# A decoder trunk with expert retrieval: v rows dealt in turn to TensorE and VectorE, weights loaded in half chunks, the final norm moved

### Which function is being tuned?

```python
h = rmsnorm(x, g_mix[l]);  proj = h @ w_in[l]          # 1024 x 6176
mix = sum over 3 mixers of sigmoid(gate_i) * (y_i @ w_branch_i[l]);  x = x + mix @ w_out[l]
h2 = rmsnorm(x, g_ffn[l])
q = (h2 @ w_q).reshape(bsz, seq, PEER_HEADS, 2, PEER_KEY_DIM // 2)
scores = jnp.einsum('bshpd,hpkd->bshpk', q, sub_keys)
top_s, top_i = lax.top_k(scores, PEER_TOPK)            # 16 of 128, for 8 heads x 2
cand = top_s[..., 0, :, None] + top_s[..., 1, None, :]
best_s, best_c = lax.top_k(cand.reshape(..., 256), PEER_TOPK)
idx = i1 * PEER_KEYS + i2;  gate = softmax(best_s)     # 128 picks per token
act = gelu(einsum('tkd,td->tk', u[idx], xc))
x = x + einsum('tk,tkd->td', gate * act, v_e[idx])
return rmsnorm(x, g_final)                             # after both layers
```

### What was edited?

TensorE takes 40 of the 128 v rows in the first three stages, every second one from pick 48 on; VectorE takes the other 40 of those 80 in small groups between the steps of the routing, and none after it. In the last stage TensorE takes every fourth row. Weights are loaded and released in halves of up to 1 MB, in six slots of the same total size. The two halves of the last gate chunk are kept in two of them from a layer's first tile to its second, so the second tile doesn't load them; at times when they hold nothing these two slots serve other pieces. The loops over heads are unrolled. The dots given out in the third and fourth `dense_first` are dealt out differently (`FILLS`). The final norm of the first tile moves from ahead of the last dots to between the last adds.

```diff
--- before
+++ after
...
-            + [("wa", BR0 + 1), ("wb", BR0 + 3), ("wc", BR0 + 5), (("wo", 0), WO0), (("wo", 1), WO0 + 1),
+            + [("wa", BR0), ("wb", BR0 + 2), ("wc", BR0 + 4), (("wo", 0), WO0), (("wo", 1), WO0 + 1),
                (("pq", 0), PQR0), (("pq", 1), PQR0 + 2)])
-W_AT = {name: i for i, (name, _) in enumerate(W_CHUNKS)}
-NW = len(W_CHUNKS)
-W_SLOTS = 3
-W_EXTRA = 2
-W_WORDS = 4096
+BRANCHES = ("wa", "wb", "wc")
+W_PIECES = [(name, half) for name, _ in W_CHUNKS for half in range(2)]
+W_AT = {piece: i for i, piece in enumerate(W_PIECES)}
+USE_OF = dict(W_CHUNKS)
+FIRST_HALVES = [name for name, _ in W_CHUNKS if name not in BRANCHES]
+NW = len(W_PIECES)
+RING = 8
+W_SLOTS = 4
+W_KEPT = ((("gate", 5), 0), (("gate", 5), 1))
+W_EXTRA = RING // 2
+W_AHEAD = 2
+W_WORDS = 2048
 def weight_slots():
-    lasting = W_AT["wc"]
-    slots, fills, olds, last, turn = [], [], [], {}, 0
+    kept = {W_AT[piece]: W_SLOTS + i for i, piece in enumerate(W_KEPT)}
+    first, past = min(kept), max(kept)
+    ring = range(W_SLOTS + len(kept), W_SLOTS + len(kept) + W_EXTRA)
+    slots, fills, olds, last, count = [], [], [], {}, {}
     for n in range(STAGES * NW):
-        if n < lasting:
-            slot = n % (W_SLOTS + W_EXTRA)
-        elif n == NW:
-            slot = W_SLOTS + W_EXTRA - 1
+        s, i = divmod(n, NW)
+        if i in kept:
+            slot = kept[i]
+            if s % TILES:
+                slots.append(slot)
+                fills.append(count[slot])
+                olds.append(None)
+                last[slot] = n
+                continue
+        elif n < W_AT["wc", 0]:
+            free = list(range(W_SLOTS)) + list(ring) + (list(kept.values()) if i < first else [])
+            slot = min(free, key=lambda z: last.get(z, -1))
+        elif s == 1 and i < W_AHEAD:
+            slot = ring[W_EXTRA - W_AHEAD + i]
         else:
-            slot, turn = turn % W_SLOTS, turn + 1
+            lent = s % TILES == 0 and s > 0 and i < first or s % TILES and i > past
+            slot = min(list(range(W_SLOTS)) + (list(kept.values()) if lent else []), key=lambda z: last.get(z, -1))
         olds.append(last.get(slot))
         last[slot] = n
+        count[slot] = count.get(slot, 0) + 1
         slots.append(slot)
-        fills.append(slots.count(slot))
+        fills.append(count[slot])
...
-FILLS = ((0, 0, 0, 0, 0), (0, 8, 16, 16, 2), (12, 0, 34, 10, 2), (12, 0, 34, 10, 2))
+FILLS = ((0, 0, 0, 0, 0), (0, 8, 16, 16, 2), (20, 12, 14, 10, 2), (20, 12, 14, 10, 2))
 ADDS = (6, 3, 10, 4, 10)
 GATE_HALVES = (1, 2, 3, 4, 5, 6, 7, 8)
-PE_HEADS = (3, 4)
-PE_PICKS = len(PE_HEADS) * TOPK
+PE_LIST = tuple(range(48, PICKS, 2))
+PE_LAST = tuple(range(1, PICKS, 4))
+IN_ROUTE = (2, 3, 3)
...
+        def pe_picks(s):
+            return PE_LAST if s == STAGES - 1 else PE_LIST
+        def pe_rows(s):
+            return sum(len(pe_picks(j)) for j in range(s))
+        def dve_picks(s, phase):
+            return [k for k in range(PICKS) if not (phase and k in pe_picks(s))]
+        def dve_rows(s, phase):
+            return 2 * PICKS * s - pe_rows(s) + phase * PICKS
...
+            def load_half(s, name, half):
+                n = s * NW + W_AT[name, half]
+                if (name, half) in W_KEPT and s % TILES:
+                    return
                 old = W_OLD[n]
                 if old is not None:
-                    sp.wait_ge(proj_ready.sem, proj_ready.at(old // NW, W_CHUNKS[old % NW][1]))
-                src = source(s // TILES, name)
-                sp.dma_start(w_slot(s, name, src.shape[1], src.shape[2]), src).then_inc(w_in_sem[W_SLOT[n]], 16)
+                    (was, part), t = W_PIECES[old % NW], old // NW
+                    if was in BRANCHES:
+                        sp.wait_ge(proj_ready.sem, proj_ready.at(t, USE_OF[was] + part))
+                    elif part == 1:
+                        sp.wait_ge(proj_ready.sem, proj_ready.at(t, USE_OF[was]))
+                    else:
+                        sp.wait_ge(half_used.sem, half_used.at(t, FIRST_HALVES.index(was)))
+                src = source(s // TILES, name, half)
+                sp.dma_start(w_slot(s, name, half, src.shape[1], src.shape[2]), src).then_inc(w_in_sem[W_SLOT[n]], 16)
+            def load_weights(s, name):
+                for half in range(2):
+                    load_half(s, name, half)
...
-                head, n = divmod(k, TOPK)
-                if phase and head in PE_HEADS:
-                    pool.wait_ge(pe_rows_used, pe_rows(s, head) + n + 1)
+                if phase and k in pe_picks(s):
+                    pool.wait_ge(pe_rows_used, pe_rows(s) + pe_picks(s).index(k) + 1)
                 else:
-                    pool.wait_ge(rows_used, dve_rows(s, phase, head) + n + 1)
+                    pool.wait_ge(rows_used, dve_rows(s, phase) + dve_picks(s, phase).index(k) + 1)
...
-                for j in range(PE_PICKS):
-                    n = s * PE_PICKS + j
+                for j, k in enumerate(pe_picks(s)):
...
+            gelu(STAGES - 1)
+            diagonals(STAGES - 1)
             for t in range(TILES):
-                if t == TILES - 1:
-                    gelu(STAGES - 1)
-                    diagonals(STAGES - 1)
-                    nc.scalar.activation(stat[:, 12:13], eps[:, 0:1], ACT.Sqrt)
...
+                    self.picks = dve_picks(s, phase)
+                def part(self, n):
...
+                    for k in self.picks[self.i:self.i + n]:
+                        slot, fills = divmod_ring(row_step(self.s, self.phase, k))
+                        dve.wait_ge(row_in[slot], fills * 16)
+                        step(self.s, slot, k, dve_rows(self.s, self.phase) + self.i)
+                        self.i += 1
...
-                    route(s, first, n)
+                    route(s, first, n, adds)
                     if s == 0 and n <= first < HEADS - n:
                         dots.part(EARLY)
                 if s > 0:
-                    adds.over()
-                    adds.heads(HEADS - 2 - PE_HEADS[-1])
-                    adds.part(TOPK)
+                    adds.rest()
                     adds.sums()
...
+                    adds.part(IN_ROUTE[0])
...
+                    adds.part(IN_ROUTE[1])
...
+                    adds.part(IN_ROUTE[2])
...
-            final_norm(0)
             dots = Retrieval(STAGES - 1, 0)
-            dots.heads(HEADS)
+            dots.rest()
             coefficients(STAGES - 1)
             adds = Retrieval(STAGES - 1, 1)
-            adds.part(TOPK)
-            adds.heads(PE_HEADS[0] - 1)
-            adds.over()
-            adds.heads(HEADS - 2 - PE_HEADS[-1])
-            adds.part(TOPK)
+            adds.part(40)
+            final_mean(0)
+            adds.part(44)
+            final_rows(0)
+            adds.rest()
             adds.sums()
-            final_norm(1)
+            final_mean(1)
+            final_rows(1)
...
+            def half_chunk(s, use, name, half, width):
+                w_arrived(s, name, half)
+                bank = proj[bank_of(s, use)] if half else begin(s, use)
+                w = w_slot(s, name, half, KC // 2, width)
+                for c in range(KC // 2):
+                    k = half * KC // 2 + c
+                    last = nc.tensor.matmul(bank[:, 0:width], hT[:, k, :], w[:, c, :], start=(k == 0), stop=(k == KC - 1))
+                if half:
+                    end(last)
+                else:
+                    last.then_inc(half_used.sem, 1)
...
-                for j in range(PE_PICKS):
-                    slot = j % RING
-                    pe.wait_ge(row_in[slot], (row_step(s, 1, PE_HEADS[0] * TOPK + j) // RING + 1) * 16)
-                    pe.wait_ge(diag_ready, s * PE_PICKS + j + 1)
+                for j, k in enumerate(pe_picks(s)):
+                    slot = k % RING
+                    pe.wait_ge(row_in[slot], (row_step(s, 1, k) // RING + 1) * 16)
+                    pe.wait_ge(diag_ready, pe_rows(s) + j + 1)
...
-                                                start=(j == 0), stop=(j == PE_PICKS - 1))
+                                                start=(j == 0), stop=(j == len(pe_picks(s)) - 1))
...
```

More of the change, by code:

```diff
@@ L145, in trunk @@
         rows = sb("rows", [P, RING, D])
-        weights = sb("weights", [P, W_SLOTS, W_WORDS])
+        weights = sb("weights", [P, W_SLOTS + len(W_KEPT), W_WORDS])
         ident = sb("ident", [P, P])
@@ L264, in trunk @@
         gmix_in = sem("gmix_in")
-        w_in_sem = [sem(f"w_in{i}") for i in range(W_SLOTS + W_EXTRA)]
+        w_in_sem = [sem(f"w_in{i}") for i in range(W_SLOTS + len(W_KEPT) + W_EXTRA)]
         row_in = [sem(f"row_in{i}") for i in range(RING)]
@@ L270, in trunk @@
         proj_ready = mark("proj_ready", USES)
+        half_used = mark("half_used", len(FIRST_HALVES))
         proj_free = [sem("proj_free0"), sem("proj_free1")]
@@ L312, in freed, with w_slot @@
             return (s * USES + use) // 2 + 1
```

(100 more changed lines are left out.)

1 line of the change is left out of this document (removed).

### What did one profiled run look like?

One profiled execution on the slowest core, in us unless ns is written; L12 is line 12 of the kernel. 1 busy time (PEld: TensorE's weight loads), 2 busy tenths in 40 slices (PEclk: granted clock), 3 DMA queues, 4 the chain that ended last, 5 costly groups with the idle time before them and its releaser, 6 DMA issues.

```text
span 1935.3 us, 11185 instructions
## 1 busy us (share of the span) xinstructions
PE 998.5 (52%) x2670; PEld 487.5 (25%) x2670; DVE 1498.9 (77%) x2816; ACT 240.0 (12%) x531; POOL 974.3 (50%) x1028
## 2 busy tenths in 40 slices
PE   7988843755693184554587068373769100000650
PEld 3443421332341142222243033132324000000320
DVE  1133997998799946888889956798889889999358
ACT  2231101121020011012021011012112010000100
POOL 0000345655546634555546635555545657776564
PEclk9989876777797597675789578686779655555775
DMA  9945899999999999999998999999998989999997
GB/s 332 338 181 187 320 352 400 406 409 377 401 384 356 344 390 401 405 409 382 402 391 316 388 353 401 405 407 406 368 363 280 377 332 410 410 410 384 344 342 289
DMA packets 229487, 704.07 MB, mean 364 GB/s; under 512 B 18401, under 2 KB 37649, under 8 KB 229427
## 3 DMA queue, kind: packets, MB, share of 16 engines
q0 software_dynamic: 147456, 536.94, 72.1%
q1 hardware_dynamic: 81971, 166.46, 23.4%
HBM read 702.00 MB, written 1.32 MB: 363 GB/s over the span
## 4 chain that ended last, share of the span: by engine, by line
DVE 46%; DMA 27%; PE 17%; issue 6%; POOL 1%; ACT 1%; DVEq 1%; SPq 0%
DVE acc L672 19%; DMA rows<-peer_u,index 18%; DVE rows L662 14%; PE proj L1122 8%; DMA rows<-peer_v,index 7%; PE psT L1316 3%; PE psO L1316 3%; DMA weights<-w_in 2%; PE proj L1144 1%; POOL rows L451 1%; DVE gates L1036 1%; DVE gates L1034 1%; DVE gates L1037 1%; DVE topi L990 1%; DVE topi L983 1%
## 5 line engine op out<-in xcount | busy, mean ns | idle before, releaser
L451 POOL DMA_INDIRECT rows<-peer_u,index x512 | 482.5, 942 | 592.6 <-DVE rows L662 319.9
L662 DVE SCALAR_TENSOR_TENSOR rows<-rows,acc 128x1024 f32<-128x1024 f32 x512 | 611.3, 1218 | 88.7 <-DMA rows<-peer_u,index 81.3
L451 POOL DMA_INDIRECT rows<-peer_v,index x512 | 491.6, 960 | 350.9 <-DVE acc L672 198.9
L672 DVE SCALAR_TENSOR_TENSOR acc<-rows,coef,acc 128x1024 f32<-128x1024 f32 x376 | 484.4, 1288 | 126.3 <-DMA rows<-peer_v,index 88.6
L1122 PE MATMUL proj<-weights,hT 128*128 128x512 f32 (+2 forms) x768 | 357.8, 627 | 40.8 <-DMA weights<-w_in 31.0
L1316 PE MATMUL psT<-rows,attention 128*128 128x512 f32 x256 | 132.9, 601 | 301.6 <-DMA rows<-peer_v,index 299.9
L1122 PEld LDWEIGHTS proj<-weights,hT 128*128 128x128 f32 x768 | 160.1, 213 | 222.8 <-issue 162.8
L1316 PEld LDWEIGHTS psT<-rows,attention 128*128 128x128 f32 x256 | 48.8, 192 | 362.8 <-issue 362.8
L1144 PE MATMUL proj<-weights,hT 128*128 128x512 f32 x240 | 137.9, 728 | 0.0
L1316 PE MATMUL psO<-rows,attention 128*128 128x512 f32 x256 | 131.7, 596 | 0.0
L1114 PE MATMUL proj<-ident,hrow 128*128 128x128 f32 x64 | 14.0, 374 | 171.4 <-DVE hrow L757 150.1
(11 more groups left out here) (177 smaller groups left out, 916.4 us busy)
## 6 DMA issues: line engine op xcount, KB each, us to landing
weights<-w_in SPq DMA_DIRECT2D x33, 2048.0 KB, 19.4
weights<-w_in SPq DMA_DIRECT2D x11, 1536.0 KB, 15.7
weights<-w_out SPq DMA_DIRECT2D x8, 2048.0 KB, 19.2
weights<-w_pq SPq DMA_DIRECT2D x8, 2048.0 KB, 26.0
rows<-peer_u,index POOLq DMA_INDIRECT x512, 8.7
rows<-peer_v,index POOLq DMA_INDIRECT x512, 6.6
rows<-w_in SPq DMA_DIRECT2D x3, 2048.0 KB, 17.6
weights<-w_c SPq DMA_DIRECT2D x4, 1536.0 KB, 11.7
```

Source lines behind the costliest of these rows:

```text
L451: pool.indirect_dma_start(rows[:, k % RING, :], None, (peer_u, peer_v)[phase], bass.IndirectOffsetOnAxis(ap=index[:, s % 2, k:k + 1], axis ...
L662: V.scalar_tensor_tensor(out=rows[:, slot, :], in0=rows[:, slot, :], scalar=1.0, in1=acc[:, :], op0=ALU.mult, op1=ALU.mult, accum_out=acts ...
L672: V.scalar_tensor_tensor(out=after, in0=rows[:, slot, :], scalar=coef[:, bass.ds(k, 1)], in1=before, op0=ALU.mult, op1=ALU.add).then_inc(r ...
```

### How long did it take before?

| | us |
|---|---|
| median of 3 runs (lowest to highest) | 1936.42 (1934.76 to 1940.58) |
| the profiled execution, its own time | 1937.15 |
| its span | 1935.3 |

### What was predicted before the run?

It took u stretches as bound by DMA, v rows after the routing as VectorE's time, and the last v phase as DMA's once blocks go. 34 + 3 + 7 + 23 + 3 = 70, less 5, is 65 us: 1872 us, range 1838 to 1908.

### Did it help?

The kernel now needs 2.3% less time.

The changed kernel takes 1891.49 us (median of 4 runs, 1890.86 to 1897.13); the kernel before, in 4 runs beside and before it, 1938.12 us. The ratio is 0.9767, 95% interval 0.9742 to 0.9792: 2.3% faster, inside the range that was predicted, 19.5 us above the 1872 us that were forecast.

A forecast was written before the change was run, and what follows sets the result against it.

The forecast's parts named there:

- The first term: In the first three retrievals: VectorE loses 8 adds in each of three tiles at 1.4 us, 34 us in all.
- the second term: In the routing of the first three retrievals: VectorE's adds in gaps of the routing chain save about 3 us in all.
- The other side: Tile starts, gates, routing: TensorE waits for halves, runs rows at 3.8 us, giving about 1950 us; slower had chance 0.06.
- the two large terms: 37 us expected in the v stretches and what precedes them, and 26 us in the last retrieval.

### Why was the prediction right, and 20 us too large?

**The main cause of the 45 us.** Two things made them. In the last retrieval, whose 128 v rows are used with no dense work beside them (the last v phase), TensorE and VectorE now use v rows at the same time: 20.9 us. In the three retrievals woven into dense work TensorE takes 40 v rows instead of 32, and can, because VectorE's adds run between them during the routing: the three v stretches, each from the write of `h2row` ahead of the routing to the last add, are 25.6 us shorter, and 21.7 us of that went when only the order and number of TensorE's rows and the adds in the routing were put back. Putting the last block back gave 1915.2 us, putting the routing back gave 1911.8 us, against 1891.5 us for the change and about 1937 us before: 23.7 and 20.3 us, 44 us together. The other 3.9 us of the three retrievals stayed; with the routing as before, VectorE's time there in neither work nor row waits is 23.1 us, where the kernel before has 27.3, and the unrolled loops, which no run put back, are a possible cause.

**What the rest gave.** Nothing in sum: the two stretches between these retrievals, in which VectorE takes u rows, went from 481.6 to 482.4 us. That sum hides parts. In the kernel before, VectorE stood in each of them for one square root of ScalarE (us in total, times, longest):

```profile
DVE stat L796 <- ACT stat L485: 20.9, 1, 20.9
DVE stat L796 <- ACT stat L485: 20.3, 1, 20.3
```

With the dots dealt out otherwise these waits are gone, but 14.9 and 21.7 us of other waits for ScalarE came, while TensorE's waits for weights rose from 11.7 and 11.9 to 25.0 and 27.6 us. The halves and the new dealing of the dots were not taken apart.

**The last v phase: right.** The prediction said that it would fall from 186 us to the 163 us that DMA needs for its rows, and the tail by 3 us more for the final norm's move. It fell from 185.7 to 164.8 us, at 400 GB/s where it had 354, and the u phase ahead of it by 2.2 us: 23.1 us for 26. With TensorE's 32 rows in one block again it took 185.3 us, with one VectorE wait of 47.6 us. The Trainium skill, Perfetto Trace Analysis, section Optimization Strategy, says that where the most-contended engine changes over time, interleaving those regimes may help; this phase agrees, with its 20.9 us. The 400 GB/s of this phase, and the 410 of the fastest stretches, lie above the 358 GB/s that the Trainium skill, HBM Reference, section Specifications (TRN2), gives as a core's share, and below the about 425 GB/s that it gives for a core streaming alone, which is the case here.

**VectorE's adds in the routing: an add spared is time only in the new order, and the order itself has a cost.** The prediction counted 34 us for 24 adds less and 3 us more for adds that would fill gaps in the sorting chain. From the kernel with the old routing to the changed one the three v stretches lost 21.7 us, not 37. The first term holds with rows in turn: going from 32 to 40 shortened the three v stretches by 32.1 us. In a block, the same 8 rows made them 4.9 us longer. The step that failed is the second term, which took the new order for a gain of its own. At the same 32 rows, dealing them in turn made the stretches 10.4 us longer than one block did. Filled gaps did give back some 12 us (VectorE's time in neither work nor row waits fell from 23.1 to 17.0 us, its busy time from 396.2 to 390.4 us), but its waits for v rows rose from 16.8 to 39.1 us.

| TensorE's rows | one block, no adds in the routing | in turn, adds in the routing |
|---|---|---|
| 32: time; three v stretches | 1911.8; 436.1 us | 1926.2; 446.5 us |
| 40: time; three v stretches | 1919.2; 441.0 us | 1891.5; 414.4 us |

Neither part gains alone. Forty rows in a block outlast the routing (in the first stretch they end at 609.7 us, the routing at 592.5 us), and VectorE waits 10.9 us for the slots behind them. Thirty-two in turn bring VectorE's waits and no saving of work.

**Where those waits come from.** The changed kernel's timeline (start us, us, engine, line; idle before and what ended it) shows it in the third routing:

```profile
1428.53 6.17 PE L1156 MATMUL proj<-weights,hT 128*128 128x512 f32 x14
1430.46 2.66 DVE L715 SCALAR_TENSOR_TENSOR acc<-rows,coef,acc 128x1024 f32<-128x1024 f32 x2
...
1435.81 2.66 DVE L715 SCALAR_TENSOR_TENSOR acc<-rows,coef,acc 128x1024 f32<-128x1024 f32 x2
...
1438.48 1.10 PE L1343 MATMUL psT<-rows,attention 128*128 128x512 f32 x2 [0.59 <-ACT attention L518]
...
1440.71 0.94 POOL L498 DMA_INDIRECT rows<-peer_v,index  x1 [12.87 <-PE psO L1343]
...
1447.32 1.29 DVE L715 SCALAR_TENSOR_TENSOR acc<-rows,coef,acc 128x1024 f32<-128x1024 f32 x1 [6.07 <-DMA rows<-peer_v,index]
```

TensorE is still at the second half of the query product and its transposes, and makes its first v row only at 1438.48 us. Gathers go in order into eight slots, four of which hold its rows. VectorE uses its own four, and then GpSimd has stood 12.87 us for TensorE's first release: VectorE stops for 6.07 us, a gather behind. This happens with no weights in flight. GpSimd stands in the same way at the start of the other two routings, for 8.71 and 8.58 us:

```profile
543.65 0.94 POOL L498 DMA_INDIRECT rows<-peer_v,index  x1 [8.71 <-PE psO L1343]
```

```profile
991.06 0.94 POOL L498 DMA_INDIRECT rows<-peer_v,index  x1 [8.58 <-PE psO L1343]
```

There the next tile's weights are in flight too. With that load held back until the routing was half done, VectorE's waits up to that point were 10.8 us in place of 16.0 and 11.5 in place of 12.7. So weight traffic made some 6 of these 28.7 us. Single waits of 4.1 and 4.7 us, like the 6.07 us of the third routing, were left without it. The load had only been moved: the waits after it rose from 1.8 to 18.2 us in the two stretches, and the kernel took 1903.2 us. That a TensorE that starts sooner would remove the waits was not tried.

**Keeping the gate chunk: bytes saved, time not.** The prediction counted 7 us for 4 MB that need not be moved, less 5 us for new waits on half chunks. Loading the chunk for every tile, with all six half slots in rotation, took 1893.3 us, in whose interval the change lies. The step that failed is that bytes are time in a stretch of u rows because it is bound by DMA. With the chunk kept, VectorE waited 32.3 us for u rows in place of 39.6, and then 10.2 us for ScalarE's exponentials, a wait that wasn't there without it: the kept halves fill two of the six slots, TensorE gets through four halves before its first wait for weights in place of six, and the products and copies ahead of the exponentials come later. TensorE's waits for weights in halves were 61.1 us in the whole kernel, where whole chunks had 31.0 us. Of these, 52.6 and 23.6 us stand in the two stretches of u rows between the retrievals, which kept their length.

**Ahead of the routing.** The three stretches from the first add of v rows to the write of h2row grew by 3.4 us in all, 203.6 us also with the routing put back, so rows and routing are not the cause. That was not in the sum, and its cause was not isolated.

**The other side did not come.** The prediction's strongest way to a slower kernel had TensorE wait 25 to 30 us for half chunks in each of three tiles, and run at 3.8 us a row through the routing, on the slow clock. Its waits for weights rose by 30.1 us in the whole kernel, the longest from 5.2 to 5.8 us; the 15.8 us that the prediction reads as a wait at a start is the step of the load in the chain, and TensorE stood only 5.2 us there. In the v stretches TensorE was busy 101 of 141 us where it had been busy 78 of 147, was granted 0.96 in place of 0.77 of 2.4 GHz, and its matmuls on rows kept their median of 592 ns.

The sum again: 37 us expected in the v stretches and what precedes them, 22.2 measured (25.6 less the 3.4 ahead of the routing); 26 in the last retrieval, 23.1 measured; 2 from weights, none measured. That is 45 us for 65: within the range because the two large terms came in part, while the waits at the ring and the worth of the saved bytes were misjudged.

### What carries over to other kernels?

When two engines share one ring that is filled in order, the engine that starts late holds up the rows of the other: count that wait before dealing rows in turn. Price a deal of work between engines and the order that makes it possible as one thing, since here 8 rows more in each of three retrievals cost 7 us in one order and saved 35 us in the other. A DMA share near 1.0 doesn't make bytes time: look for what the consumer waits for next once the bytes are gone.

### What did the runs show of the hardware?

TensorE's granted clock differed with how the same work was spread: with 40 rows in turn over the whole routing the v stretches had a mean of 0.96 to 0.97 of 2.4 GHz; with 40 rows in a block, 0.81. With 32 rows it was 0.85 to 0.86 in turn and 0.77 in a block. In the last v phase, with one row in four, it had 0.74 (0.73 to 0.82 in the runs that keep this order), and its matmuls into `psO` a median of 1057 ns in place of 592 ns. That shows no cost: the phase takes 164.7 us at 0.82 and 164.8 us at 0.74, with DMA at a share of 1.01 in both.
